# Dense products outside the experts' loop as two matmuls of 64 stationary columns side by side

### Which function is being tuned?

```python
def token_mixer(x, w_in, ..., w_out):
    h = jnp.einsum('bsd,de->bse', x, w_in)          # 1024 -> D_IN
    parts = jnp.split(h, np.cumsum(IN_SIZES)[:-1].tolist(), axis=-1)
    ...                                             # mLSTM, SSD, dilated attention, GLA
    y = jnp.concatenate([y_ml, y_ssm, y_at, y_gla], axis=-1)
    return jnp.einsum('bse,ed->bsd', y, w_out)

def moe(x, ...):
    scores = jax.nn.sigmoid(xf @ router_w)          # top 8 of 64 experts, in groups
    ...
        hb = jax.nn.silu(xb @ w_gate[e]) * (xb @ w_up[e])   # 1024 -> 256
        yb = (hb @ w_down[e]) * gate[:, None]               # 256 -> 1024
    ...
    shared = (jax.nn.silu(xf @ sh_gate) * (xf @ sh_up)) @ sh_down
    return acc[:T] + shared

for l in range(2):
    x = layer_norm(ALPHA * x + token_mixer(x, ...), ln1_g[l], ln1_b[l])
    x = layer_norm(ALPHA * x + moe(x, ...), ln2_g[l], ln2_b[l])
```

### What does the change do?

A helper makes each of the five groups of products as two matmuls: stationary columns 0 to 63 write partitions 0 to 63 of the result, columns 64 to 127 the rest, with the same moving data. The products of the first two tiles (`unit_of_tile`), the router's, the mixers' own and the experts' are as they were.

```diff
+            def beside(out, weights, moving, **ends):
+
+                for c in (slice(0, 64), slice(64, P)):
+                    mm = pe.matmul(out[c], weights[:, c], moving, **ends)
+                return mm
+
...
-                                    mm = pe.matmul(bank[:, m * T:(m + 1) * T], w[:, k, c:c + P], XT3[:, k, :],
+                                    mm = beside(bank[:, m * T:(m + 1) * T], w[:, k, c:c + P], XT3[:, k, :],
                                                    start=(k == 0), stop=(k == KD - 1))
                         else:
                             for k in range(KD):
-                                mm = pe.matmul(bank, XT3[:, k, h * P:(h + 1) * P], w[:, k, :],
+                                mm = beside(bank, XT3[:, k, h * P:(h + 1) * P], w[:, k, :],
                                                start=(k == 0), stop=(k == KD - 1))
...
-                            mm = pe.matmul(ps[4 + 2 * t + n], XT3[:, k, t * P:(t + 1) * P],
+                            mm = beside(ps[4 + 2 * t + n], XT3[:, k, t * P:(t + 1) * P],
                                            wo[:, k, n * 512:(n + 1) * 512], start=(i == 0 and k == 2 * m),
                                            stop=(i == 3 and k == 2 * m + 1))
...
-                        mm = pe.matmul(ps[4 + t], XT3[:, k, t * P:(t + 1) * P], sh_w[:, :, k, :],
+                        mm = beside(ps[4 + t], XT3[:, k, t * P:(t + 1) * P], sh_w[:, :, k, :],
                                        start=(k == 0), stop=(k == KD - 1))
...
-                        mm = pe.matmul(ps[SHARED_BANK[q]], shT[:, k, t * P:(t + 1) * P],
+                        mm = beside(ps[SHARED_BANK[q]], shT[:, k, t * P:(t + 1) * P],
                                        sh_d[:, k, n * 512:(n + 1) * 512], start=(k == 0), stop=(k == 1))
```

### What did one profiled run look like?

One profiled execution on the slowest core, in us unless ns is written; L12 is line 12 of the kernel. 1 busy time (PEld: TensorE's weight loads), 2 busy tenths in 40 slices (PEclk: granted clock), 3 DMA queues, 4 the chain that ended last, 5 costly groups with the idle time before them and its releaser, 6 DMA issues.

```text
span 1362.4 us, 17708 instructions
## 1 busy us (share of the span) xinstructions
PE 1327.6 (97%) x6198; PEld 646.1 (47%) x6198; DVE 616.5 (45%) x1347; ACT 288.6 (21%) x552; POOL 0.2 (0%) x4
## 2 busy tenths in 40 slices
PE   8999989999999999999999999899999999999995
PEld 7646453434444443444476465434444443444442
DVE  2455662443434344344454566433434344343435
ACT  2333221111111111111242342111111111111111
POOL 0000000000000000000000000000000000000000
PEclk9999999999999999999999999999999999999998
DMA  6733629999999999999756327399999999999993
GB/s 230 301 124 124 273 106 357 412 413 413 415 412 413 413 415 413 413 413 414 305 198 251 116 72 314 129 403 414 413 413 413 414 415 413 413 414 415 413 413 144
DMA packets 95005, 455.36 MB, mean 334 GB/s; under 512 B 6128, under 2 KB 6512, under 8 KB 75376
## 3 DMA queue, kind: packets, MB, share of 16 engines
q1 hardware_dynamic: 94960, 454.76, 83.4%
HBM read 453.69 MB, written 1.05 MB: 334 GB/s over the span
## 4 chain that ended last, share of the span: by engine, by line
PE 89%; DVE 4%; DMA 4%; ACT 1%; SPq 1%; issue 1%; DVEq 0%
PE ps L930 31%; PE ps L873 9%; PE ps L965 8%; PE psA L965 8%; PE psA L889 7%; PE ps L757 6%; PE ps L753 4%; PE psA L798 4%; DMA wbuf<-in_exp_w_up 3%; PE psA L819 2%; PE ps L889 2%; PE psA L945 2%; PE ps L717 2%; DMA stage<-in_w_in 1%; PE psA L898 1%
## 5 line engine op out<-in xcount | busy, mean ns | idle before, releaser
L930 PE MATMUL ps<-wbuf,XT 128*64 128x512 f32 x1024 | 230.7, 592 | 0.9 <-DMA wbuf<-in_exp_w_up 0.8
L930 PE MATMUL ps<-wbuf,misc 128*64 128x512 f32 x1024 | 230.7, 592 | 0.0
L1707 DVE SCALAR_TENSOR_TENSOR misc<-misc,ps 128x256 f32<-128x256 f32 x64 | 30.8, 481 | 378.8 <-ACT misc L1205 378.8
L930 PEld LDWEIGHTS ps<-wbuf,XT 128*64 128x64 f32 x1024 | 73.4, 137 | 147.6 <-issue 144.4
L930 PEld LDWEIGHTS ps<-wbuf,misc 128*64 128x64 f32 x1024 | 73.4, 137 | 146.5 <-issue 146.5
L873 PE MATMUL ps<-SelR,X 128*128 128x512 f32 x512 | 129.7, 405 | 1.5 <-DVE misc L1671 0.9
L1251 DVE TENSOR_TENSOR ACC<-ACC,psA 128x512 f32<-128x512 f32 x192 | 125.7, 682 | 1.6 <-DVE X L1284 0.2
L965 PE MATMUL ps<-wbuf,misc 128*64 128x512 f32 x512 | 124.0, 605 | 0.0
L965 PE MATMUL psA<-wbuf,misc 128*64 128x512 f32 x512 | 120.7, 592 | 0.0
L889 PE MATMUL psA<-Y,SelT 128*128 128x512 f32 x384 | 116.5, 412 | 0.0
L757 PE MATMUL ps<-stage,XT 128*128 128x512 f32 x256 | 114.3, 601 | 0.0
(11 more groups left out here) (279 smaller groups left out, 1144.5 us busy)
## 6 DMA issues: line engine op xcount, KB each, us to landing
wbuf<-in_exp_w_gate SPq DMA_DIRECT2D x128, 1024.0 KB, 15.2
wbuf<-in_exp_w_up SPq DMA_DIRECT2D x128, 1024.0 KB, 18.1
wbuf<-in_exp_w_down SPq DMA_DIRECT2D x64, 2048.0 KB, 16.6
stage<-in_w_in SPq DMA_DIRECT2D x12, 2048.0 KB, 7.7
stage<-in_w_out SPq DMA_DIRECT2D x8, 1024.0 KB, 6.7
rowp<-in_rows SPq DMA_DIRECT2D x4, 1024.0 KB, 6.8
stage<-in_w_in SPq DMA_DIRECT2D x2, 1024.0 KB, 4.8
wbuf<-in_sh_w_gate SPq DMA_DIRECT2D x2, 1024.0 KB, 4.9
```

The costliest lines, as they stand in the source:

```text
L930: mm = pe.matmul(ps[0][64 * e:64 * e + CAP, :], XG[k][:, CAP * (2 * p + e):CAP * (2 * p + e + 1)], wgu[b][:, e, :, k, :], start=(k == 0), ...
L1707: dve.scalar_tensor_tensor(Hh, HS, gslot, ps[0][:, F:2 * F], ALU.mult, ALU.mult)\
```

### What were the times without the change?

| | before |
|---|---|
| median of 3 runs | 1363.38 us |
| the profiled execution: its own time, its span | 1364.28 us, 1362.4 us |
| TensorE matmuls (PE) | 1327.6 us busy (97%), 6198 |
| TensorE weight loads (PEld) | 646.1 us busy (47%), 6198 |
| VectorE, ScalarE busy | 616.5 us (45%), 288.6 us (21%) |
| mean granted TensorE clock | 0.992 |
| L819, shared gate and up: 64 matmuls | 28.4 us busy |
| L827, shared down: 24 and 8 matmuls | 12.5 and 3.9 us busy |
| chain that ended last | PE 89%, DVE 4%, DMA 4% |

### What happened to the run time?

Run time stayed within half a per cent, up by 0.38%.

The changed kernel took 1367.67 us (median of 9 runs, 1366.52 to 1371.68) against 1363.3 us before (9 runs beside it, 1361.39 to 1366.69). The ratio is 1.0038 with a 95% interval of 1.0024 to 1.0051: slower by 4.4 us by the medians and by 5.2 us by the ratio (3.3 to 7.0).

A forecast was written before the change was run, and what follows sets the result against it. TensorE was taken as the limit outside the experts' loop. Under 1 us for 512-column pairs, 0 to 3 us allowed for 256-column ones and unsized small effects were summed as about 0 to +1 us: 1363.8 us, range 1359.5 to 1368.5.

The forecast's parts named there:

- likeliest case: Whole kernel: time within 0.2% of before, chance 0.62, with 1363.8 us predicted.
- TensorE is the limit there: Outside the experts' loop: TensorE busy 97% of the span, so what the changed matmuls gain or lose reaches the end.
- A pair of halves in one chain costs what the whole matmul does: 512-column products: two halves overlap and match the whole within 1 ns, under 1 us over 480 matmuls.
- The 256-column products: Products at 223 ns each, needing a half every 111 ns with twice the weight loads: 0 to 12 ns a pair allowed.
- A little is lost where a half chain ends before a whole matmul: At ends of half chains: one half of the array stands empty; no size given.
- a little that might be won: In the halved products: one half loads weights while the other streams; no size given.
- The other side that was named: 736 matmuls: side by side hides 9 ns of weight switching each, about 1357 us; faster by over 0.2% had chance 0.15.

### Why was the prediction right in its time and wrong in its likeliest case?

**Main cause.** The change is slower by 4.4 us by the medians, 5.2 us by the ratio, and mainly because the array has to be switched more often between whole matmuls and halves: from the products ahead of the first changed chain to the loop, the shape changes 45 times in each layer, against 21 times before. A switch costs 0.10 to 0.19 us, about the same around short and long streams. With whole and halved products alternating within each sum of eight, which adds 274 switches, the kernel took 42.7 us more than before; with as many halved products, but in one block per sum, which adds 62, it took 11.9 us more; with halves in the output projection alone, which adds 16, 1.7 to 2.0 us more. The 48 switches that the change adds would make some 6 us at 0.13 us each; some of them fall where TensorE waits for another engine anyway and cost less there (one such wait shrank from 0.69 to 0.44 us).

At a switch the weights of the next shape are not loaded while the last matmuls stream: in the trace of the alternating kernel their load starts together with their own matmul (both at 84.47 us), where between two groups of whole matmuls it starts 0.11 to 0.21 us ahead. The Trainium skill, page "TensorEngine Tiling (Array Packing)", section Key Properties, says that changing the tiling mode, not just the tile, drains TensorE. This case's traces agree: two switches around a product cost 0.33 us, with 256 and with 512 columns.

**A second, smaller cause.** About 1.1 us of the loss is no switch. In each layer TensorE waits 0.52 and 0.56 us for a transfer of input weights ahead of the first 512-column chain. That transfer landed 8.5 us after its issue in both layers, against 7.5 and 7.1 us before. It landed after 8.5 us, too, in both layers of the kernel with the halves in one block per sum, though TensorE reached that place 0.5 us later after the issue, and after 8.6 us in layer 2 of the alternating kernel, where the chain began only some 2 us afterwards; so the lateness is the transfer's and not the switch's.

**TensorE is the limit there, so its time goes straight into the end: right.** The part ahead of the experts' loop grew by 2.71 us in layer 1, 5.4 us for two layers, and the kernel by 4.4 to 5.2 us.

**A pair of halves in one chain costs what the whole matmul does: right.** The three large groups took 113.0, 57.0 and 56.7 us busy after 114.3, 57.2 and 56.4 us, of which 1.6 us before were a spell at the lower clock. A chain with matmuls of another shape on both sides, before as after, took 7.06 us whole and 7.01 us as halves. That halves overlap was read from the experts' loop, and it holds: with the halves of the input projection made one after the other, so that neighbours lie in the same half, the kernel took 114 us more.

**The 256-column products, for which 0 to 3 us were allowed because twice the weight loads might not fit: nothing came of it.** A chain of 16 products took 7.06 us against 7.00 to 7.10 us before. Their loads fitted. (The forecast's sum of 0 to 1 us did not carry the 3 us it had allowed here.)

**"A little is lost where a half chain ends before a whole matmul": this is the step that failed, by its size.** It was given no number, set against a little that might be won, and left out of a sum of 0 to 1 us. It is the main cause, some 4 us. It was said of one end of a chain only, and as empty columns; what the trace shows is that the matmuls on both sides pay, in the output projection 0.15 us on a chain and 0.14 us on the whole transposes behind it, and that there are many such ends. Counting how often the change would make whole and half matmuls follow each other, 24 times more in each layer, at 0.1 us, would have given about 5 us and "slower". The 0.1 us stood in the profile before: a chain of 16 whole matmuls of 512 columns took 6.87 us with whole matmuls on both sides, 6.97 us with another shape on one side and 7.06 us with another shape on both. The likeliest case, no difference above 0.2%, got 0.62 and did not come. The time itself, 1367.67 us, is within the range of 1359.5 to 1368.5 because the range was wide, not because its sum held.

**The other side that was named, faster by hiding 9 ns of weight switching per matmul: did not happen.** The chain of 32 in the output projection, with whole matmuls on both sides, took 13.73 us before, 429 ns each, so in a long chain there was next to nothing to hide. The 9 ns were read from a chain of 16 that ends in a matmul of another shape; they were largely that switch (6.97 against 6.87 us, 6 ns of the 9), divided by 16.

**What stays open.** Why the transfer of input weights lands 8.5 us after its issue in some kernels and 7.1 to 7.5 us in others was not tried, nor whether the change brings it about: with halves in the output projection alone it landed after 7.2 us in both layers, in the alternating kernel after 7.4 us in layer 1 and 8.6 us in layer 2. How much each of the 48 switches costs in its place was not measured either; the price is a mean of each kernel.

### What carries over to other kernels?

Matmuls of 64 stationary columns side by side gained nothing here, in float32 with 256 and 512 moving columns, where 128 columns were to be had: the pair streams as long as the whole. They belong where the stationary side is really 64 wide, and then in long runs: count in the timeline how often the shape of tile changes between neighbours, and put 0.1 to 0.2 us on each change, less where TensorE waits there anyway. When the groups by line show the same busy time and the kernel is slower, read the timeline from start to start across the borders of the groups, with the lines that were not touched.

### What did the runs show of the hardware that was not expected?

- A switch costs the same around 256 and 512 moving columns (0.33 us for two), so it is a fixed price and not a share of the stream.
- Where one half's sum of matmuls hands over to the other half's, about 3.5 matmuls ran beside others (a chain of 32 took 12.22 us, 28.5 steps of 0.429 us), so that work for the free half did not wait until the first half was done. Halves in turn therefore cost 114 us and not 168.
- The granted clock fell for short whiles in the middle of the kernel. Windows of the kernel before, all engines' busy times between length and clock:

```profile
760.00:768.00 8.00, 6.20 (x21) 2.74 (x19) 4.19 (x20) 5.88 (x14) 0.00 (x0) 1.00 0.40 169
768.00:772.00 4.00, 4.00 (x8) 1.99 (x9) 2.07 (x3) 0.49 (x1) 0.00 (x0) 0.57 0.00 0
772.00:777.00 5.00, 5.00 (x12) 1.90 (x10) 0.00 (x0) 0.00 (x0) 0.00 (x0) 1.00 0.00 0
```

  A mean of 0.57 in 4 us says that the clock was mostly at the lower of its levels, 1.2 GHz, after a stretch in which TensorE had been idle for 1.8 of 8 us. The same place of the changed kernel's profile shows none (7.09 us for the chain). Such an episode is worth 1.6 us, a third of what was to be measured here. It is one reason why the two profiled executions differ by 2.3 us only and the medians by 4.4; the lower clock in the first 20 us of the kernel before is another.
